# A gather ring of ten rows instead of nine, in room taken from constants and buffers of the mixer

### What does this kernel compute?

```python
def layer(x):                                  # shapes for the whole sequence
    h = rmsnorm(x, ln1_w)                      # (1024, 1024)
    rq, rk, rv, rg, gq, gk, gv, gz, ga, gb = split(h @ w_in)
    # retention: rotary q and k, decay per head, chunked
    o_r = retention(rope(rq), rope(rk), rv)
    y_r = group_norm(o_r) * ret_norm_w * silu(rg)
    # gated DeltaNet: causal conv, l2 norm, triangular solve per chunk, state
    cq, ck, cv = silu(causal_conv(gq, gk, gv))
    kkt = (kb @ k.T) * lmask                   # lmask: decay, causal
    m = eye + where(strict, kkt, 0)            # unit lower triangular
    # u, w = solve(m, ...); q_dec = q * exp(gc); k_st = k * exp(glast - gc)
    y_g = rmsnorm(o_g, gdn_norm_w) * silu(gz)
    x = x + concat(y_r, y_g) @ w_out
    # PEER
    h2 = rmsnorm(x, ln2_w)
    ids, gate = top16_of_product_keys(h2 @ peer_wq, peer_keys)   # 8 heads x 16
    act = gelu(sum(peer_u[ids] * h2, -1))      # 128 per token
    x = x + sum((gate * act) * peer_v[ids])
    return rmsnorm(x, lnf_w)
```

### What does the change do?

The ring has ten rows. Its room comes from five places. The norm weights of the two head groups are no longer broadcast rows that VectorE multiplies into the gates; ScalarE takes them as scales for each column when it evicts the transposed mixer output (`mT`), so two evictions of 512 columns become eight of 128. The multiplication of `NT` by the strict mask is dropped (the level masks that follow select below the diagonal). The rotary table is loaded by chunk, two chunks held. `ret_qdec` is halved, and the eight operations of 128 columns that made `ret_qz` and `ret_qd` are two of 512. `expg` lies in `Pm` and `kst` in half of `rowbuf`, with one small copy that keeps the last column of `expg`. The early weight blocks use 12 buffers instead of 11.

```diff
-RING = 9
+RING = 10
-EARLY = ["w0", "w1"] + [f"uv{i}" for i in (7, 8, 0, 1, 2, 3, 4, 5, 6)]
+EARLY = ["w0", "w1"] + [f"uv{i}" for i in (8, 9, 0, 1, 2, 3, 4, 5, 6, 7)]
...
-        ropes = sb("ropes", [2, NCH, 32])
-        ret_qdec = sb("ret_qdec", [H, P])
+        ropes = sb("ropes", [2, 2, 32])
+        ret_qdec = sb("ret_qdec", [2, P])
...
-        headsb = sb("headsb", [5 * P + 2 * H])
+        headsb = sb("headsb", [2 * H])
+        normw = sb("normw", [H + 1])
...
-        expg = sb("expg", [H, P])
-        kst = sb("kst", [H, P])
+        kst = rowbuf[:, 512:1024].rearrange("p (h t) -> p h t", t=P)
...
-        qdT = kbT
+        qdT, expg = kbT, Pm
...
             for n in range(NCH):
                 c = Chunk(n)
+                if n >= 2:
+                    sp.wait_ge(*event("rot", n - 2))
+                sp.dma_start(ropes[:, n % 2, :, :], rope[n]).then_inc(rope_loaded, 16)
...
                 for j in range(2):
-                    put("mT", f"mT{j}", actT[:, 4 * j:4 * j + 4, :], c)
+                    columns("mT", f"mT{j}", lambda i: actT[:, 4 * j + i, :],
+                            lambda i: normw[:, H * j + i * (1 - j):H * j + i * (1 - j) + 1], c)
...
-                link(V.tensor_tensor(NT[:, :, :], heads(filled(dve, "kk", c)), cmask[:, :, :], ALU.mult))
-                V.tensor_tensor(NT[:, :, :], NT[:, :, :], each_head(strict), ALU.mult).then_inc(S["NT"], 1)
+                V.tensor_tensor(NT[:, :, :], heads(filled(dve, "kk", c)), cmask[:, :, :], ALU.mult).then_inc(S["NT"], 1)
...
+                V.tensor_copy(st[:, 80:84], expg[:, :, P - 1])
                 V.tensor_tensor(qdT[:, :, :], conv[:, 0:4, :], expg[:, :, :], ALU.mult).then_inc(S["qd"], 1)
...
+                dve.wait_ge(rope_loaded, 16 * n + 16)
...
                 def ret_queries():
                     dve.wait_ge(*event("retT", n))
-                    for h in range(H):
-                        V.tensor_scalar(ret_qz[:, h, :], retT[:, h // 2, :], smalls[:, 6 + h:7 + h], None, ALU.mult)
-                        last = V.tensor_tensor(ret_qd[:, h, :], retT[:, h // 2, :], ret_qdec[:, h, :], ALU.mult)
-                    last.then_inc(S["ret_qd"], 1)
+                    by_pair = lambda ap: ap.rearrange("p (j z) t -> p j z t", z=2)
+                    link(V.tensor_tensor(by_pair(ret_qz), retT[:, 0:2, :].unsqueeze(2).broadcast_to([P, 2, 2, P]),
+                                         by_pair(by_head(smalls[:, 6:10])), ALU.mult))
+                    V.tensor_tensor(by_pair(ret_qd), by_pair(ret_qz), ret_qdec[:, :, :].unsqueeze(2).broadcast_to([P, 2, 2, P]),
+                                    ALU.mult).then_inc(S["ret_qd"], 1)
...
-                    dve.wait_ge(*event("gR_in", n))
-                    gate_rows = gate_r[c.set][:, :, :].rearrange("p h d -> p (h d)")
-                    V.tensor_tensor(gate_rows, gate_rows, retw_row, ALU.mult)
...
-                def gate_weight():
-                    dve.wait_ge(*event("gG_in", n))
-                    V.tensor_tensor(gate_g[c.set][:, :, :], gate_g[c.set][:, :, :], each_head(gdnw_row), ALU.mult)
-
-
-                between = {1: ret_queries, 2: ret_decay_scores, 3: ret_moments, 4: ret_group_norm, 5: gate_weight}
+                between = {1: ret_queries, 2: ret_decay_scores, 3: ret_moments, 4: ret_group_norm}
...
                 for h in range(H):
-                    last = V.scalar_tensor_tensor(state_g[:, h, :], state_g[:, h, :], expg[:, h, P - 1:P],
+                    last = V.scalar_tensor_tensor(state_g[:, h, :], state_g[:, h, :], st[:, 80 + h:81 + h],
```

More of the change, by code:

```diff
@@ L42 @@
 CANDS = 4 * TOPK + (TOPK - 4) * 4
-TAB = 1 + 1 + 1 + 1 + LEVELS + H
+TAB = 1 + 1 + 1 + LEVELS + H
 BANKS = 6
@@ L213, in build @@
         tab = sb("tab", [TAB, P])
-        ident, causal, strict, ones = (tab[:, i, :] for i in range(4))
-        level_mask = [tab[:, 4 + i, :] for i in range(LEVELS)]
-        ret_decay = tab[:, 4 + LEVELS:4 + LEVELS + H, :]
-        ropes = sb("ropes", [2, NCH, 32])
-        ret_qdec = sb("ret_qdec", [H, P])
+        ident, causal, ones = (tab[:, i, :] for i in range(3))
+        level_mask = [tab[:, 3 + i, :] for i in range(LEVELS)]
+        ret_decay = tab[:, 3 + LEVELS:3 + LEVELS + H, :]
+        ropes = sb("ropes", [2, 2, 32])
+        ret_qdec = sb("ret_qdec", [2, P])
         smalls = sb("smalls", [10 + P // 2])
@@ L223, in build @@
         lnf_row = sb("lnf_row", [D])
-        headsb = sb("headsb", [5 * P + 2 * H])
-        retw_row, gdnw_row = headsb[:, 0:512], headsb[:, 512:640]
-        a_log, dt_bias = headsb[:, 640:644], headsb[:, 644:648]
+        headsb = sb("headsb", [2 * H])
+        a_log, dt_bias = headsb[:, 0:H], headsb[:, H:2 * H]
+        normw = sb("normw", [H + 1])
         exp_a = sb("exp_a", [H])
@@ L272, in build @@
         picked = scores.rearrange("p a (b t) -> p (a b) t", t=TOPK)
-        st = sb("st", [80])
+        st = sb("st", [84])
         of_q, of_k, root = slice(64, 68), slice(68, 72), slice(72, 80)
@@ L322, in build @@
         mix_chain, peer_chain = sem("mix_chain"), sem("peer_chain")
-        late_in = sem("late_in")
-        N_CONST, N_LATE = 5, 5
+        late_in, rope_loaded = sem("late_in"), sem("rope_loaded")
+        N_CONST, N_LATE = 6, 4
         def event(name, n, i=0):
@@ L374, in _ @@
                              (w_ab_sb[:, :, :], w_ab), (headsb[:, :], head_rows.partition_broadcast(P)),
-                             (conv_w[:, :, :], cols[:, 2 * KT:].rearrange("p (c j) -> p c j", j=4))):
+                             (conv_w[:, :, :], cols[:, 2 * KT:2 * KT + 48].rearrange("p (c j) -> p c j", j=4)),
+                             (normw[:, :], cols[:, 2 * KT + 48:])):
                 sp.dma_start(dst, src).then_inc(const_in, 16)
@@ L808, in inputs @@
                     A(exp_a[:, :], a_log, ACT.Exp).then_inc(start_up, 1)
-                    for dst, src in ((ropes[:, :, :, :], rope), (ret_qdec[:, :, :], qdec), (smalls[:, :], small),
+                    for dst, src in ((ret_qdec[:, :, :], qdec), (smalls[:, :], small),
                                      (keys_sb[:, :, :], keysT), (lnf_row[:, :], rows.partition_broadcast(P))):
@@ L1137, in mix @@
                     dve.wait_ge(late_in, 16 * N_LATE)
+                dve.wait_ge(rope_loaded, 16 * n + 16)
                 dve.wait_ge(*event("qk_in", n))
                 q1, q2 = qk_r[c.set][:, :, 0, :], qk_r[c.set][:, :, 1, :]
-                cos, sin = (ropes[:, i, n:n + 1, :].broadcast_to([P, 2 * H, 32]) for i in range(2))
+                cos, sin = (ropes[:, n % 2, i:i + 1, :].broadcast_to([P, 2 * H, 32]) for i in range(2))
                 V.tensor_tensor(ret_rot[:, :, 0, :], q1, cos, ALU.mult)
@@ L1189, in ret_group_norm @@
                     dve.wait_ge(*event("ret_norm", n))
+                    dve.wait_ge(*event("gR_in", n))
                     V.tensor_tensor(rowbuf[:, 0:512], ret_s[:, :, :].rearrange("p h d -> p (h d)"),
@@ L1218, in mix @@
                 for h in range(H):
-                    last = V.scalar_tensor_tensor(state_g[:, h, :], state_g[:, h, :], expg[:, h, P - 1:P],
+                    last = V.scalar_tensor_tensor(state_g[:, h, :], state_g[:, h, :], st[:, 80 + h:81 + h],
                                                   b2[:, P * h:P * h + P], ALU.mult, ALU.add)
                 last.then_inc(S["gdn_state"], 1)
+                dve.wait_ge(*event("gG_in", n))
                 dve.wait_ge(*event("sqrt_gdn", n))
@@ L1364, in shape_tables @@
     tables[:, 1] = i[:, None] <= i[None, :]
-    tables[:, 2] = i[:, None] < i[None, :]
-    tables[:, 3] = 1.0
+    tables[:, 2] = 1.0
     for l in range(LEVELS):
@@ L1369, in shape_tables @@
         join = (r % 2 == 1) & (c == r - 1)
-        tables[:, 4 + l] = join.T if l == 0 else join
+        tables[:, 3 + l] = join.T if l == 0 else join
     lg = np.log1p(-np.exp2(-5.0 - np.arange(H)))
@@ L1373, in shape_tables @@
     for h in range(H):
-        tables[:, 4 + LEVELS + h] = np.where(diff >= 0, np.exp(lg[h] * np.maximum(diff, 0)), 0) * 64 ** -0.5
+        tables[:, 3 + LEVELS + h] = np.where(diff >= 0, np.exp(lg[h] * np.maximum(diff, 0)), 0) * 64 ** -0.5
     inv = np.float32(10000.0) ** (-np.arange(32, dtype=np.float32) / np.float32(32))
     ang = (np.arange(SEQ, dtype=np.float32)[:, None] * inv[None, :].astype(np.float32)).reshape(NCH, P, 32)
-    ang = ang.transpose(1, 0, 2).astype(np.float64)
-    rope = np.stack([np.cos(ang), np.sin(ang)], 1).astype(np.float32)
+    rope = np.stack([np.cos(ang.astype(np.float64)), np.sin(ang.astype(np.float64))], 2).astype(np.float32)
     of = np.array([[2 * j + p // 64 for j in range(2)] for p in range(P)])
     here = (np.arange(H)[None, :] % 2 == i[:, None] // 64).astype(np.float64)
-    qdec = (np.exp(lg[:, None] * (i + 1.0)[None, :])[None] * here[:, :, None]).astype(np.float32)
+    qdec = np.exp(lg[of][:, :, None] * (i + 1.0)[None, None, :]).astype(np.float32)
```

(5 more changed lines are left out.)

### Where does the old version spend its time?

The page is one execution under the profiler, slowest core; times in us unless marked ns, Lnnn a source line. Parts: engine busy times, 40 slices in busy tenths (PEclk is TensorE's granted clock), DMA queues, the critical chain, the costliest instruction groups (busy, mean ns, idle before and its releaser), DMA issues.

```text
span 3211.9 us, 36177 instructions
## 1 busy us (share of the span) xinstructions
PE 2421.8 (75%) x12528; PEld 1407.8 (44%) x12528; DVE 2066.2 (64%) x5346; ACT 1176.7 (37%) x3387; POOL 1134.4 (35%) x1030
## 2 busy tenths in 40 slices
PE   7878678996885678997776677898778567765555
PEld 6764256762461245663453134674345124521111
DVE  4265764667658874667748884566856986486444
ACT  2132533344333532435332533335433343233222
POOL 0033332234324443334433343333433343344442
PEclk9888799998897899998988799998898688877777
DMA  8279989999999999999999999999999999999998
GB/s 332 72 303 414 402 307 400 368 419 420 385 402 414 421 413 417 407 421 421 421 403 399 421 421 409 420 418 421 421 411 389 421 421 413 421 397 422 422 421 337
DMA packets 176439, 1266.29 MB, mean 394 GB/s; under 512 B 20096, under 2 KB 20096, under 8 KB 23808
## 3 DMA queue, kind: packets, MB, share of 16 engines
q0 software_dynamic: 147456, 1073.81, 81.4%
q1 hardware_dynamic: 26928, 183.84, 14.0%
q10 hardware_dynamic: 1872, 6.33, 0.5%
HBM read 1259.71 MB, written 4.19 MB: 394 GB/s over the span
## 4 chain that ended last, share of the span: by engine, by line
PE 42%; DMA 30%; DVE 18%; ACT 8%; issue 2%; POOL 1%; ACTq 0%; POOLq 0%; DVEq 0%
DMA uv<-uv_tab,ids 23%; PE y_ps L445 14%; PE bank L502 12%; DVE uv L1022 9%; PE bank L494 8%; DMA wbuf<-w 6%; PE bank L509 2%; ACT diag L752 2%; PE y_ps L524 1%; PE bank L702 1%; DVE area L1279 1%; DVE area L1073 1%; ACT actT L780 1%; PE bank L537 1%; POOL uv L420 1%
## 5 line engine op out<-in xcount | busy, mean ns | idle before, releaser
L420 POOL DMA_INDIRECT uv<-uv_tab,ids x1024 | 1133.9, 1107 | 2047.7 <-PE y_ps L445 1689.3
L1022 DVE CUSTOM_DVE_ANT_0 uv<-uv,h 128x1024 f32<-128x1024 f32 x1024 | 1231.5, 1223 | 723.2 <-DMA uv<-uv_tab,ids 718.3
L445 PE MATMUL y_ps<-uv,diag 128*64 128x512 f32 x4096 | 1203.1, 720 | 549.9 <-ACT diag L752 527.5
L445 PEld LDWEIGHTS y_ps<-uv,diag 128*64 128x64 f32 x4096 | 291.3, 157 | 1225.7 <-ACT diag L752 750.2
L746 ACT ACTIVATE gelu<-dots 128x2 f32<-128x2 f32 x512 | 103.5, 202 | 1279.0 <-DVE dots L1022 1278.3
L502 PE MATMUL bank<-actT,wbuf 128*128 128x128 f32 x2688 | 352.8, 295 | 61.4 <-DMA wbuf<-w 46.6
L502 PEld LDWEIGHTS bank<-actT,wbuf 128*128 128x128 f32 x2688 | 339.2, 209 | 113.6 <-issue 65.3
L752 ACT ACTIVATE diag<-gated,gelu 128x64 f32<-128x64 f32 x1024 | 300.7, 340 | 59.0 <-ACT gelu L746 0.8
L742 ACT ACTIVATE gated<-smalls,gate 128x64 f32<-128x64 f32 x1024 | 293.7, 335 | 7.8 <-DVE acc L1036 7.8
L494 PE MATMUL bank<-wbuf,actT 128*128 128x256 f32 x960 | 227.6, 391 | 19.9 <-DMA wbuf<-w 17.1
L494 PEld LDWEIGHTS bank<-wbuf,actT 128*128 128x128 f32 x960 | 181.7, 194 | 89.8 <-issue 41.3
(11 more groups left out here) (212 smaller groups left out, 1918.9 us busy)
## 6 DMA issues: line engine op xcount, KB each, us to landing
wbuf<-w SPq DMA_DIRECT2D x146, 1024.0 KB, 9.5
uv<-w SPq DMA_DIRECT2D x20, 1024.0 KB, 18.4
uv<-uv_tab,ids POOLq DMA_INDIRECT x1024, 13.9
acc<-x SPq DMA_DIRECT2D x8, 512.0 KB, 12.4
y<-acc ACTq DMA_DIRECT2D x8, 512.0 KB, 7.9
rowbuf<-x SPq DMA_DIRECT2D x5, 512.0 KB, 11.4
actT_ahead<-x SPq DMA_DIRECT2D x3, 512.0 KB, 15.7
keys_sb<-keysT ACTq DMA_DIRECT2D x1, 1024.0 KB, 17.0
```

Of the source, the lines that this page charges most:

```text
L420: nc.gpsimd.indirect_dma_start(out=uv[i % RING][:, :, :].rearrange("p z d -> p (z d)"), out_offset=None, in_=uv_tab, in_offset=bass.Indire ...
L445: done = mm(y_ps[z][64 * j:64 * j + 64, :], diag[:, i % DIAGS, :], uv[i % RING][:, 1, 512 * z:512 * z + 512], start=(s % PAIRS == 0), stop ...
L1022: V.tensor_tensor_reduce(out=u, in0=u, in1=h2[n % 2][:, j, :], scale=1.0, scalar=0.0, op0=ALU.mult, op1=ALU.add, accum_out=dots[:, i % DOT ...
```

### How fast was the old version?

| what | value |
|---|---|
| median of three runs | 3215.24 us |
| profiled execution, its own time | 3213.71 us |
| span of its profile | 3211.9 us |
| mean granted TensorE clock | 0.874 of full speed |
| TensorE busy | 2421.8 us (75%) |
| VectorE busy | 2066.2 us (64%) |
| ScalarE busy | 1176.7 us (37%) |
| GpSimd busy | 1134.4 us (35%) |
| DMA | 1266.29 MB, mean 394 GB/s |
| of it the gathers' queue | 1073.81 MB, 81.4% of 16 engines' span |

### What happened to the run time?

Run time stayed within half a per cent, down by 0.31%.

The changed kernel takes 3209.68 us (median of 8 runs, 3199.68 to 3210.88), beside 3220.93 us for the kernel before (8 runs, 3211.05 to 3224.64): ratio 0.9969, 95% interval 0.9955 to 0.9982. By the ratio that is 10 us faster (the medians differ by 11). Forecast were 25 us, from 3215 to 3190 us; the time lies just outside the range, whose upper end was 3208. The base itself reads 3220.93 us over eight runs, where three had given 3215.24; what is off is the gain, 10 us for 25.

A forecast was written before the change was run, and what follows sets the result against it. The prediction took DMA traffic to bound the kernel from about 700 us on. It summed 3215 - 21 (late dips) - 3 (early slices) - 1 (the rest) = 3190 us, with a range from 3172 to 3208 us.

The forecast's parts named there:

- The bound: From about 700 us to the end: DMA traffic bounds the kernel, with undisturbed slices at 421 GB/s.
- the mixer of chunk 1 sets its own pace: Fourth to ninth slices: 41 us lost, where chunk 1's mixer and its weights set the pace.
- what a dip gives back: Once or twice a chunk the ring runs dry; a tenth row returns up to 2.5 us per dip.
- twelve late slices: Late slices short by 7 GB/s or more: smaller of 2.5 us and each loss, 26 us, 21 counted.
- 3 early: Early slices: the tenth row gives back 3 us more, beside 21 us from the late ones.
- net 1 us gained: Rest of the change: lighter VectorE work in chunks 0 and 1, against costlier mT evictions, nets 1 us gained.
- 1.8 us more: mT evictions on the chain: from 2 x 0.59 to 8 x 0.37 us, 1.8 us more.
- where 3 were counted: VectorE: strict mask and work on gates and queries save about 3 us a chunk, counting only in chunks 0 and 1.
- The way to a slower kernel: Every chunk: weight blocks land later behind one more gather, TensorE waits longer, about 3226 us; slower by over 0.3%: 0.05.

### Why was the prediction wrong in size, and right in direction?

**What made the kernel 10 us faster.** It was the lead of the gathers: how many rows GpSimd may issue beyond those that TensorE has released. With the ten buffers kept but GpSimd held to nine rows ahead, the kernel was 0.17% slower than before (1.0017); with ten rows ahead it is 0.31% faster (0.9969). So the tenth row is worth 0.48%, 15 us, and all else in the change together costs 5 us (1 to 9). The same came out with the ring cut to nine rows and the rest kept: 1.0015.

**The bound was read rightly.** The prediction said that from 700 us on the kernel is bound by DMA traffic and the row can only fill dips. The undisturbed slices read 419 to 421 GB/s after the change as well, and speeding up the transfers alone moved the whole kernel: with the ten rows begun at multiples of 512 bytes the slices read 427 GB/s and the time fell to 3164.1 us. With the rows at 416 bytes over such a multiple it was 421 GB/s and 3205.0 us, so time and rate went together, by 1.3% each. The later traces also bear out that the mixer of chunk 1 sets its own pace: the sixth slice was 307 GB/s before and is 310 after.

**The step that failed: what a dip gives back.** The prediction let each of twelve late slices return the smaller of 2.5 us and its loss, 26 us, and counted 21, plus 3 early: 24 us for the row. The row brought 15 us (about 10 to 21). The shortfalls of the slices from the tenth to the last but one point the same way: 32.1 and 37.3 us in the two new kernels with nine rows of lead, 26.4 to 29.4 us in the four with ten, on average 34.7 against 27.7. That is 7 us in the traces where 21 were counted. (The two traces with nine rows were of runs 10 and 4 us below the median of their kernel, those of the four with ten 1 us below on average, so the traces understate the row by about 6 us.) The early slices, four to nine, from which 3 us were counted, lost 41 us before and 41 after, so nothing came from there.

What the term got wrong is that each dip gives back a whole row's time, 2.5 us. The dip at 2440 us lost 5.2 us on the mean of four traces with nine rows of lead and 3.9 with ten: 1.3 us given back. In that dip three releases of buffers in succession come late, 8.6, 15.1 and 7.9 us apart where two rows take 5.0, and with nine rows they were as late (8.4, 14.6, 7.5). Of the rows that GpSimd has issued, 5.1 are still under way instead of 4.4 where dips are few, but only 3.8 instead of 3.4 just ahead of the dips (means of four traces with ten rows of lead and of four with nine). So about 0.3 to 0.4 of a row, some 1 us, is left of the tenth row's lead in the queue when a dip begins, near the 1.3 us that came back. What spends the rest was not separated. A smaller error: the largest dip counted, that of the 11th slice (385 GB/s, 6.9 us), closes without the tenth row. It is at 384 and 385 in both traces of the kernel before, and at 419 with nine rows and the rest of the change; that takes at most 2.5 us from the 21.

**The step that failed in sign: "net 1 us gained" from the rest.** Measured were 5 us lost, with an interval of 1 to 9 us. The prediction weighed only the operations, and those did not cost more than it said. It took 1.8 us more for copying the transposed mixer output (`mT`) out of TensorE's result memory in eight evictions instead of two, by multiplying the mean of one with their number; as they overlap, they keep ScalarE busy for 2.2 us where it was 1.1, and in chunk 0 they and the transposes that feed them take 0.7 us more on the chain. VectorE lost 2 us of work a chunk (2066.2 to 2050.4 us), where 3 were counted. (The 1 us is 3 less 1.8 of a single chunk, although two chunks were to count; that is a matter of 1 us.) The chain of work of the kernel before, from 127 to 146 us (start, duration, what):

```profile
127.64 1.98 PE bank L469 x8
129.62 0.02 issue
129.65 0.61 ACT actT L774
130.25 0.04 issue
130.30 15.62 PE bank L494 x64
```

and that of the kernel after:

```profile
127.11 1.13 PE bank L472 x4
128.25 0.02 issue
128.27 2.19 ACT actT L783 x8
130.46 0.04 issue
130.50 16.91 PE bank L497 x64
```

Here the changed kernel comes into the transposes 0.5 us ahead and leaves the evictions 0.2 us behind. Then the same 64 matmuls of the output projection take 16.9 us and not 15.6, and the granted clock from 130 to 160 us is 0.73 and not 0.83. This repeats: 15.6 and 15.7 us at 0.83 and 0.82 in two traces of the kernel before, 16.7 to 17.0 us at 0.73 to 0.76 in eight of kernels with the new body. What lowers the clock there is open. The first gather goes out at 181.2 and 181.9 us in the two traces before, at 181.8 to 184.3 us in those eight, 183.2 on the mean: some 1.7 us lost in a stretch where the DMA has next to nothing to do. The other piece is one that no count of operations shows. The room was made by shrinking constants ahead of the ring, and so the ring moved. Every row then takes 0.3% longer (421.4 to 420.2 GB/s), which over 1266 MB would be 9 us. With the ring put back on its former remainder the rate returned to 421.4, but the time only came to 3205.0 us (0.9966), so how much of the 5 us it is stays open. Against these costs stand the lighter work on VectorE and the dip that closed.

**The rivals.** The way to a slower kernel was that weight blocks land later behind one more gather. A block of weights takes a median of 9.5 us from issue to landing before and after. TensorE's waits for them were 46.6 + 17.1 us before and 47.7 + 17.3 us after, as the waits of TensorE in the kernel after show:

```profile
PE bank L505 <- DMA wbuf<-w: 47.7, 22, 4.7
...
PE bank L497 <- DMA wbuf<-w: 17.3, 10, 3.1
```

That rival falls. The one found afterwards, that twelve early buffers push weight blocks into the crowded part, is not shown: with eleven of them the kernel took 3204.65 us (0.9960), 3 us less and within the intervals, and with nine rows of lead eleven and twelve stood at 1.0015 and 1.0017.

### What carries over to other kernels?

A deeper ring under a saturated DMA paid only at the dips here, and the dip looked at returned about half of one row's time. Before counting on a whole row, look how many rows are under way just ahead of each dip, and whether another part of the change closes it anyway. Whoever makes room by shrinking buffers moves all that lie behind them: print the start addresses before and after. Here 32 unused bytes a partition ahead of the ring brought 37 us, more than twice what 8 KB a partition for the tenth row brought.

### What did the runs show of the hardware?

The rate of the gathers depends on where their destination begins in SBUF, the memory on the chip that holds the ring. Rows of 8 KB, written to each of 128 partitions, ran at 420.2 to 420.3 GB/s with buffers 480 bytes over a multiple of 512 (seen in five traces, with rings of 9, 10 and 11 rows), at 421.4 GB/s with 416 bytes over (four traces), and at 426.7 GB/s on the multiple (one trace). The median 8 KB packet of the gathers took 313, 312 and 309 ns in the DMA records. The time followed the large step: from 416 bytes over to the multiple, 3205.0 to 3164.1 us, 1.3% less for a rate 1.3% higher. It did not resolve the small one. Whether the boundary that counts is 512 or 256 bytes was not separated.

The Trainium skill, in "DMA: Bandwidth & Descriptors", section "How a descriptor splits into AXI transactions", says that a descriptor is cut into transactions of 256 bytes, which must start at multiples of 256, so that a descriptor which starts in between also pays for the bytes from the boundary below up to its start. It says this of reads, and counts in beats of 32 bytes. Carried over to the writes here, as an estimate by that page: remainders over 256 of 0, 160 and 224 bytes would cost 256, 261 and 263 beats for the 8 KB of a partition, steps of 2.0% and 0.8%. The runs agree in order, and measure less: 1.3% and 0.3%.

A longer queue of gathers left the rate alone: 420.2 GB/s with nine rows, 420.3 with eleven, while the median from issue to landing went from 14.0 to 16.9 and 19.1 us.
